# SBUF places handed over by waits at the first work on a buffer instead of common fences, and rotary keys rotated on VectorE instead of GpSimd

### What does this kernel compute?

```python
h = rms_norm(x, g_in)                       # x: 2 x 4096 x 2048
(c_q, c_kv, k_pe, z_mla, q_swa, k_swa, v_swa, z_swa, q_mem, z_mem) = split_cols(h @ w_in, IN_SIZES)
# A: latent attention, 8 heads, block-causal over 64-frame chunks
q  = rms_norm(c_q, g_q) @ w_uq              # 128 plain + 64 rotary columns per head
kv = rms_norm(c_kv, g_kv) @ w_ukv           # 128 key + 128 value columns per head
k_pe = apply_rope(k_pe, cos, sin)           # 64 rotary key columns, one set for all heads
y_mla = softmax(q_nope @ k_nope + q_pe @ k_pe) @ v * silu(z_mla)
# B: windowed attention with sinks and a bias; C: attention into 256 memory rows
y_swa = swa_attention(q_swa, k_swa, v_swa, sinks, rel_table) * silu(z_swa)
y_mem = memory_attention(q_mem, rms_norm(mem, g_mem), w_mem_kv) * silu(z_mem)
out = rms_norm(x + concat(y_mla, y_swa, y_mem) @ w_out, norm_final)
```

### What was edited?

Four things change, all of them in the planner and in the waits that it emits.

1. The epochs go. For every buffer the planner lists the earlier owners of its bytes. The first operation of each engine on the buffer (ScalarE, VectorE, GpSimd, SyncE) waits until TensorE, ScalarE and VectorE have done what the plan puts ahead of those owners' ends. Other operations carry no such wait. Lifetimes must be 1.5 us apart in the plan, and among 400 packings the one with the least tight handovers is kept.
2. The three operations of the rotary key move from GpSimd to VectorE. GpSimd has only loads left.
3. The plan starts each role at its own time (12, 19, 24, 26 us, not 9 us), adds 6 us to the two small transfers of the rotary key, so that the work behind them stands later in the lists, and charges ScalarE 1 us (0.6 us on role 3) more when it picks who copies a result out of PSUM. The look-ahead and the number of early gates per role are set anew.
4. Phase 3 takes up waiting follow-on work as it comes, not all of it before the phase begins.

```diff
-BEGIN, LATE, MB_US = 9.0, .2, 2.95
-TUNE = ((6, 6, 1.2, 3, 8, 4), (6, 0, 1.2, 3, 8, 6), (6, 0, 2.6, 4, 5, 6), (6, 2, 2.6, 4, 6, 6))
+APART = 1.5
+BEGIN, PARTED, LATE, MB_US, SWAP = 9.0, (12.0, 19.0, 24.0, 26.0), .2, 2.95, 6.0
+TUNE = ((10, 6, 1.2, 3, 7, 6, 1.0), (8, 0, 1.2, 3, 8, 6, 1.0), (10, 0, 2.6, 4, 5, 6, 1.0), (8, 2, 2.6, 4, 5, 6, 0.6))
...
-        self.busy = {e: [] for e in ENGINES}
+        self.busy = {e: [(0.0, PARTED[role])] if e in ("act", "dve") else [] for e in ENGINES}
-        self.now = BEGIN
+        self.now = PARTED[role]
-        self.ahead, self.mem, self.spread, self.nh, self.gates, self.late = TUNE[role]
+        self.ahead, self.mem, self.spread, self.nh, self.gates, self.late, self.copy = TUNE[role]
...
+            self.first[name, eng] = min(self.first.get((name, eng), (a, self.seq, op)), (a, self.seq, op))
...
-        t = self.load("sp", t, ("kw", u), "kw%d" % (u % 2), [ku, kw], 4)
+        t = self.load("sp", t, ("kw", u), "kw%d" % (u % 2), [ku, kw], 4, 0.0, SWAP)
         k = 1 if self.T[u] == 2 * c else 2
-        t = self.put("pool", max(t, self.end["cs", u]), ("rope", u), k * 2.3, [ku, kw, cs, kx, ky], 3 * k)
-        self.load("sp", t, ("ky", u), "ky%d" % (u % 2), [kx, ky], 2)
+        t = self.put("dve", max(t, self.end["cs", u]), ("rope", u), 3 * k * on_vector(c), [ku, kw, cs, kx, ky], 3 * k)
+        self.load("sp", t, ("ky", u), "ky%d" % (u % 2), [kx, ky], 2, 0.0, SWAP)
...
+        ends["act"] += self.copy
...
-        self.due(True)
         self.load_fin()
...
+            while not all(("yA", 3, u) in self.end for u in self.units_in(k)):
+                self.now = max(self.now, min(x[0] for x in self.coming))
+                self.due()
+            self.due()
...
+        self.claims = {}
+        for n in before:
+            for eng in ("act", "dve", "pool", "sp"):
+                if before[n] and (n, eng) in self.first:
+                    op = self.first[n, eng][2]
+                    t = max(span[m][1] for m in before[n])
+                    self.claims[eng, op] = max(t, self.claims.get((eng, op), 0.0))
...
-def enter(R, w, k):
-    if k >= 1:
-        for x in ("pe", "act", "dve", "pool"):
-            w.wait_ge(x, R.passed[x][k - 1])
+def claim(R, w, eng, op):
+    t = R.claims.get((eng, op), 0.0)
+    for x in ("pe", "act", "dve"):
+        w.wait_ge(x, R.passed(x, t))
...
-        if k == "epoch":
-            enter(R, w, op[1])
+        claim(R, w, "dve", op)
...
+        elif k == "rope":
...
+            w.wait_ge("dve", tick["dve"]["ku", u])
+            w.wait_ge(*landed["cs", u])
+            w.wait_ge(*landed["kw", u])
+            for p, m in (((0, 128), c),) if n == c else (((0, 64), c), ((64, 128), n)):
...
+                tt(ku[p, 0:m], ku[p, 0:m], cs[p, 0, 0:m], mult).then_inc(S["dve"], 1)
+                tt(kw[p, 0:m], kw[p, 0:m], cs[p, 1, 0:m], mult).then_inc(S["dve"], 1)
+                w.wait_ge("dve", t + 2)
+                tt(M.t["kpx%d" % u][p, 0:m], ku[p, 0:m], kw[p, 0:m],
+                                add).then_inc(S["dve"], 1)
```

More of the change, by code:

```diff
@@ L118, in __init__ @@
         self.coming = []
-        self.size, self.span = {}, {}
+        self.size, self.span, self.first = {}, {}, {}
         self.landed, self.drawn = {}, {}
         self.end = {}
-        self.ahead, self.mem, self.spread, self.nh, self.gates, self.late = TUNE[role]
+        self.ahead, self.mem, self.spread, self.nh, self.gates, self.late, self.copy = TUNE[role]
         self.copier, self.nq, self.qps, self.qp_at, self.qp_end = {}, 0, {}, [], []
@@ L144, in slot, with lives @@
         return s
-    def lives(self, on, a, b):
+    def lives(self, on, a, b, eng, op):
         for name in on:
@@ L155, in put, with load @@
         self.list[eng].append((s, self.seq, op, ticks))
-        self.lives(on, s, s + dur)
+        self.lives(on, s, s + dur, eng, op)
         self.end[op] = s + dur + LATE
         return s + dur + LATE
-    def load(self, eng, ready, op, sem, on=(), n=1, mb=0.0):
+    def load(self, eng, ready, op, sem, on=(), n=1, mb=0.0, more=0.0):
         s = self.slot(eng, ready, .06 * n if eng == "sp" else .5 * n)
@@ L168, in load @@
         d = mb * MB_US
-        t = a + (2 * d if 2 * d <= both else d + both / 2) + .1 * n
+        t = a + (2 * d if 2 * d <= both else d + both / 2) + .1 * n + more
         if mb:
             self.line[eng] = t
-        self.lives(on, s, t + 1.4)
+        self.lives(on, s, t + 1.4, eng, op)
         self.end[op] = t + 1.4
@@ L206, in pe @@
         self.list["pe"].append((self.now, self.seq, job, 1))
-        self.lives(on, self.now, self.now + cost)
+        self.lives(on, self.now, self.now + cost, "pe", job)
         self.now += cost
@@ L1176, in number @@
             self.list[eng].sort(key=lambda x: x[:2])
-        self.bound = [t for t in EPOCHS(self)]
         self.tick = {e: {} for e in ENGINES}
-        self.passed = {e: [] for e in ENGINES}
-        self.order = {}
-        self.count = {}
+        self.order, self.ticked, self.count = {}, {}, {}
         for eng in ENGINES:
-            k, at, out = 0, 0, []
+            at, self.order[eng], self.ticked[eng] = 0, [], []
             for key, _, op, ticks in self.list[eng]:
[L1185 to L1189, removed]
+                self.order[eng].append(op)
                 if op in self.drawn:
@@ L1196, in number, with passed @@
                     self.tick[eng][op] = at
[L1197 to L1200, removed]
+                    self.ticked[eng].append((key, at))
         self.place()
-    def epoch_of(self, key):
-        return sum(key >= b for b in self.bound)
+    def passed(self, eng, t):
+        return max([at for key, at in self.ticked[eng] if key < t], default=0)
     def place(self):
         names = [n for n in self.size if n in self.span]
-        ep = {n: (self.epoch_of(self.span[n][0]), self.epoch_of(self.span[n][1])) for n in names}
+        for n in names:
+            if n[:3] == "xo_":
+                self.span[n] = (self.span[n][0], self.stop)
         nbytes = {}
@@ L1213, in place @@
             nbytes[n] = (int(np.prod(shape[1:])) * (2 if dt == BF16 else 4) + 31) // 32 * 32
-        names = [n for n in names if n not in FIXED]
+        span = self.span
+        mine = [n for n in names if n not in FIXED]
         here = {n: FIXED[n] for n in FIXED if n in nbytes}
-        near = {n: [m for m in nbytes if not (ep[m][1] + 2 <= ep[n][0] or ep[n][1] + 2 <= ep[m][0])] for n in names}
+        near = {n: [m for m in names if not (span[m][1] + APART <= span[n][0] or span[n][1] + APART <= span[m][0])] for n in mine}
         rnd = np.random.RandomState(3)
-        top = None
+        best = None
         for trial in range(400):
-            c = (1, 5, 20, 60, 200)[trial % 5]
+            c = (1, 5, 20, 60, 200)[trial % 5] * 2.0
             f = 0.0 if trial < 5 else .4
-            g = {n: nbytes[n] ** (1 + trial // 5 % 2) * (ep[n][1] - ep[n][0] + c) * rnd.uniform(1 - f, 1 + f) for n in names}
+            g = {n: nbytes[n] ** (1 + trial // 5 % 2) * (span[n][1] - span[n][0] + c) * rnd.uniform(1 - f, 1 + f) for n in mine}
             at = dict(here)
-            for n in sorted(names, key=lambda n: -g[n]):
+            for n in sorted(mine, key=lambda n: -g[n]):
                 a = 0
@@ L1230, in place @@
                 at[n] = a
[L1231 to L1245, removed]
+            top = max(at[n] + nbytes[n] for n in at)
+            before = {n: [m for m in names if at[m] < at[n] + nbytes[n] and at[n] < at[m] + nbytes[m] and span[m][1] <= span[n][0]]
+                      for n in mine} if best is None or top <= SBUF1 - SBUF0 else {}
+            tight = sum(max(0.0, 8.0 - span[n][0] + max(span[m][1] for m in before[n])) for n in before if before[n])
+            key = (max(top, SBUF1 - SBUF0), tight)
+            if best is None or key < best[0]:
+                best = (key, at, before, top)
+        _, self.at, before, self.top = best
+        self.claims = {}
[5 more added lines that the diff above has]
+                    self.claims[eng, op] = max(t, self.claims.get((eng, op), 0.0))
 class Waits:
@@ L1307, in tensor @@
         k = op[0]
-        if k == "epoch":
-            continue
         for x, y in R.before.get(op, ()):
@@ L1517, in tensor @@
                 w.wait_ge(x, tick[x]["k", p, u])
-                w.wait_ge("pool", tick["pool"]["rope", u])
+                w.wait_ge("dve", tick["dve"]["rope", u])
                 w.wait_ge(*landed["ky", u])
@@ L1601, in scalar @@
         k = op[0]
-        if k == "epoch":
-            enter(R, w, op[1])
-        elif k == "sq":
+        claim(R, w, "act", op)
+        if k == "sq":
             _, u, i = op
@@ L1791, in vector @@
         k = op[0]
-        if k == "epoch":
-            enter(R, w, op[1])
-        elif k == "gain":
+        claim(R, w, "dve", op)
+        if k == "gain":
             _, u, kc = op
@@ L1865, in vector @@
             if u >= 2:
```

(28 more changed lines are left out.)

### What does the profiler show before the change?

The page is one execution under the profiler, slowest core; times in us unless marked ns, Lnnn a source line. Parts: engine busy times, 40 slices in busy tenths (PEclk is TensorE's granted clock), DMA queues, the critical chain, the costliest instruction groups (busy, mean ns, idle before and its releaser), DMA issues.

```text
span 782.3 us, 14696 instructions; the slowest of 8 cores (704.8 to 782.3 us)
## 1 busy us (share of the span) xinstructions
PE 669.4 (86%) x4259; PEld 361.2 (46%) x4259; DVE 411.3 (53%) x665; ACT 454.4 (58%) x620; POOL 60.5 (8%) x103
## 2 busy tenths in 40 slices
PE   0479988677988779388998999999999999889995
PEld 0136663333454535155553466446545634634442
DVE  0347546455563444344755576656755677734334
ACT  0334545637454547475467888888888887612221
POOL 2201221020213020101000000000000000000000
PEclk9999998999989989789999999999999999989998
DMA  8890996546766968824000000000000199223422
GB/s 210 168 211 23 215 179 108 106 82 134 180 138 121 193 128 191 168 41 85 3 0 22 1 2 17 6 2 1 22 1 2 26 205 239 72 108 115 154 108 108
DMA packets 22307, 76.19 MB, mean 97 GB/s; under 512 B 3640, under 2 KB 6712, under 8 KB 19904
## 3 DMA queue, kind: packets, MB, share of 16 engines
q0 software_dynamic: 11904, 52.21, 34.4%
q1 hardware_dynamic: 10304, 22.85, 8.7%
HBM read 111.51 MB, written 6.29 MB: 151 GB/s over the span
## 4 chain that ended last, share of the span: by engine, by line
PE 67%; DMA 9%; issue 7%; DVE 6%; ACT 6%; SPq 1%; POOL 1%; ACTq 1%; DVEq 0%; POOLq 0%
PE psd L1304 67%; DMA kw_r<-ku_r 5%; DMA xms_r<-xm 2%; ACT sq_r L1622 1%; DMA xr_r<-xu 1%; SPq L2222 1%; DVE z_r L1788 1%; DMA qv_r<-qu_r 1%; ACT pmb_r L1738 1%; ACTq L2332 1%; DVE acc_r L1788 1%; DVE qt_r L1788 1%; DVE K_r L2025 1%; ACT ze_r L1673 1%; ACT ze_r L1671 1%
## 5 line engine op out<-in xcount | busy, mean ns | idle before, releaser
L1738 ACT ACTIVATE pmb_r<-psd 128x1024 bf16<-128x1024 f32 x180 | 172.6, 1010 | 16.9 <-PE psd L1304 15.4
L1304 PE MATMUL psd<-x_r,w_r 128*128 128x512 bf16 (+1 forms) x896 | 161.3, 337 | 3.5 <-ACT pw_r L1706 2.8
L1304 PEld LDWEIGHTS psd<-x_r,w_r 128*128 128x128 bf16 x896 | 89.3, 101 | 69.1 <-issue 15.8
L1304 PE MATMUL psd<-Qn_r,K_r 128*128 128x256 bf16 (+2 forms) x496 | 107.1, 320 | 0.2 <-ACT rim_r L1598 0.2
L1304 PE MATMUL psd<-pmb_r,V_r 128*128 128x256 bf16 (+2 forms) x496 | 91.4, 318 | 0.1
L1788 DVE TENSOR_TENSOR p_r<-pmb_r,pmb_r 128x1024 bf16<-128x1024 bf16 x80 | 54.6, 689 | 62.0 <-ACT pmb_r L1738 51.8
L1622 ACT ACTIVATE sq_r<-xr_r 128x1024 bf16<-128x1024 bf16 (+1 forms) x49 | 48.1, 989 | 31.3 <-PE psd L1304 16.0
L1788 DVE TENSOR_TENSOR qt_r<-qt_r,sq_r 128x1024 bf16<-128x1024 bf16 (+1 forms) x63 | 39.8, 631 | 49.2 <-ACT sq_r L1622 26.8
L1304 PEld LDWEIGHTS psd<-pmb_r,V_r 128*128 128x128 bf16 x496 | 48.0, 98 | 28.5 <-issue 0.6
L1304 PEld LDWEIGHTS psd<-Qn_r,K_r 128*128 128x128 bf16 x496 | 40.9, 98 | 41.2 <-issue 29.8
L1304 PE MATMUL psd<-Qp_r,kpy_r 64*128 64x256 bf16 (+2 forms) x248 | 55.5, 319 | 2.1 <-DVE K_r L2025 1.6
(11 more groups left out here) (158 smaller groups left out, 882.2 us busy)
## 6 DMA issues: line engine op xcount, KB each, us to landing
w_r<-wti POOLq DMA_DIRECT2D x28, 512.0 KB, 11.7
xr_r<-xu POOLq DMA_DIRECT2D x12, 1024.0 KB, 12.6
wo_r<-wo POOLq DMA_DIRECT2D x4, 2048.0 KB, 21.5
xo_r<-xo SPq DMA_DIRECT2D x6, 1024.0 KB, 5.9
out<-xo_r SPq DMA_DIRECT2D x10, 512.0 KB, 2.7
xs_r<-xu POOLq DMA_DIRECT2D x4, 1024.0 KB, 16.4
w_r<-wmk POOLq DMA_DIRECT2D x8, 512.0 KB, 8.9
wkv_r<-wkv POOLq DMA_DIRECT2D x4, 512.0 KB, 18.9
```

The source lines that it names most:

```text
L1304: return e.matmul(out, lhsT=l, rhs=r, start=s0, stop=s1, skip_group_check=True)
L1738: e.activation(out=M.t[R.ring("pmb", n)][:, :, 0:c], in_=M.two(R.bank["front", n][0], c), func=AF.Exp, scale=MLA_SCALE).then_inc(S["act"], 1)
```

### How long did it take before?

| | us |
|---|---|
| time, median of 3 runs | 792.78 (786.42 to 800.12) |
| profiled execution: its time | 783.89 |
| its span, core 5 (role 3), the slowest | 782.3 |
| other cores: role 3 / role 2 / role 1 / role 0 | 777.7 / 769.0, 760.9 / 754.0, 757.9 / 706.0, 704.8 |

### Did it help?

Change in run time: -5.0%.

The changed kernel took 748.93 us (median of 4 runs), the kernel before 789.6 us (median of 4). The ratio is 0.9503, with a 95% interval from 0.9397 to 0.9609: about 5% faster.

The account below looks back on a forecast made before the run. TensorE bounds the kernel but idles in phase 1. On core 5, 26 us of idle regained, a few more from clock, less 2 for rotations: 782 becomes about 754; timed runs lie 1% higher, so 758 us, range 738 to 780.

Parts of the forecast that it names:

- The idle comes from the fences: Core 5, 100 to 360 us: fences leave TensorE idle 54 us, of which the prediction took 26 us back.
- the fuller clock: Core 5: less TensorE idle was to bring a few us more through a higher granted clock.
- The 4 us that it added: Whole kernel: timed runs lie about 1% over the profiled one, so 754 us on core 5 became 758 us.
- Because GpSimd, held by the late swap, holds all others: Phase 1: GpSimd waited 38.7 us for the rotary key's swap; fences made every engine wait for GpSimd.
- the swap's 37 us of the chain: Core 5: the rotary key's small swap held 4.7% of the chain that ended last, its issue another 1.0%.
- The rotations cost VectorE 2 us net: Core 5: rotations add about 2 us per unit, nine units, to half-busy VectorE; the sum loses 2 us.
- The road to the other side: VectorE waits in order for the swap, blocking copies and squares, 4 us per unit: about 820 us; slower by over 2%, 0.05.
- Core 6 gains about 8 us and caps the sum: Core 6, swap only 0.9% of its chain, span 757.9 us: gains perhaps 8 us, nearly slowest, capping the gain.

### Why was the prediction right in time and mostly wrong about the road?

The prediction said 758 us, between 738 and 780; measured are 748.93, and 742.4 on core 5, for which its sum gave 754 out of 782.

**The main cause.** The kernel became faster because ScalarE and VectorE no longer wait at every 2 us of the plan for all that the other engines, TensorE above all, had been given up to then. With only the fences replaced by waits at the first work on a buffer, the kernel took 750.24 us, 0.9545 [0.9507, 0.9583] of the kernel before; the whole change took 748.93, or 0.9503. With the fences' waits put back for ScalarE and VectorE alone it took 780.58 us (0.9953); put back for GpSimd and SyncE alone, 750.93 (0.9586). That the waits on TensorE are the larger part is read from the trace and by difference: fences that look at GpSimd alone cost 10.6 us, and no run tells TensorE's share from what ScalarE and VectorE ask of each other.

**How the fences cost.** At the start of phase 1 VectorE's multiplication by the gain stood 5.73 us, and ScalarE's square 5.17 us, behind 16 matmuls that neither needs; then TensorE stood 2.13 us for that multiplication. With the fences back on ScalarE and VectorE alone the same three waits were 6.46, 5.91 and 2.14 us; with only the fences replaced 61 matmuls ran there in one piece. Over the first 360 us of core 5 the squares stood 28.9 us behind matmuls and the gains 15.1; both rows are gone after. The rows fit this reading: a fence turns each slip of one engine against the plan into a stop of those that had work ready, and what they then deliver late stops the first engine in turn. The late issue of loads is a consequence: the last load of x started at 253.8 us in place of 283.2 with only the fences replaced, and fencing the loads' own engines cost nothing that could be measured.

**"The idle comes from the fences": right, and its size came close in part by luck.** The prediction took back 26 of 54 us of TensorE's idle time on core 5 between 100 and 360 us, and no row gave that share. Ahead of attention's first product with V, the mark for the end of phase 1, the trace has for the kernel before and the changed one (window, length, TensorE's busy time first):

```profile
0.00:415.70 415.70, 323.75 (x2056) 183.61 (x2057) 197.13 (x368) 209.27 (x312) 58.42 (x99) 0.93 0.62 127
```

```profile
0.00:385.50 385.50, 317.76 (x2056) 180.72 (x2057) 206.83 (x396) 207.25 (x315) 38.88 (x72) 0.95 0.68 137
```

The idle time fell by 24.2 us, and the busy time of the same 2056 matmuls by 6.0, at a mean granted clock of 0.95 against 0.93: the fuller clock to which the prediction gave no number, and its sum some 4 us. But 7.9 of the 24.2 us lie ahead of 100 us, where it had counted nothing. And with only the fences replaced the idle time fell by 31.6 us and the stretch by 38.0, so the fences were worth more than the 26 us, and other parts of the change gave some back. The 4 us that it added because the timed runs lay 1% above the profiled one had no ground: the kernel before had medians of 784.0 to 787.5 us in the later groups, against 783.89 profiled.

**"Because GpSimd, held by the late swap, holds all others": this is the step that failed, in its size.** It took the waits that ended in the rotation on GpSimd (18.6 us in two waits of VectorE) and the swap's 37 us of the chain as the sign of that road. Adding only GpSimd's fence to the kernel with first-work waits cost 10.6 of the 37 us, though ScalarE and VectorE then stood 39.1 and 26.4 us behind the rotation on core 5. With GpSimd's count taken out of the full fences for seven of nine units of role 3, the kernel before took 782.3 us, 0.994 [0.9907, 0.9972]: 4 to 5 us, while ScalarE's squares stood 40.5 us behind matmuls in place of 28.9. That run kept the longest stall, 12.0 us of VectorE behind one of the last two rotations and 11.1 of TensorE behind VectorE, so it does not price the whole road; as an estimate, that is some 16 us if those 11 came back whole, still under half of the 37. A wait for several semaphores is put down to the one that came last, so a row that names GpSimd did not say that the others would have let the engine go.

**"The rotations cost VectorE 2 us net": too small.** At equal plan numbers of before, moving the rotation from GpSimd to VectorE made the kernel 10.0 us slower (750.24 to 760.26 us, intervals apart). With the new numbers the medians differ by 8.4 us in the same direction (740.56 against 748.93), across groups whose intervals overlap. The operations themselves are faster on VectorE, so it is not their length. The likely reason is that VectorE takes its list in order and waits for the swap: 48.8 us on core 5 with the old numbers, 15.8 with the new ones. GpSimd waited as well, 81.4 us in six waits with only the fences replaced, without such a price. The move also reorders the plan, and no run separates the two. The road to the other side that the prediction named, VectorE blocked by the swap, fits this, and was smaller than the gain.

The Trainium skill, GPSIMD Engine Reference, section Engine selection, advises VectorE for elementwise work on a tile, GpSimd being about 2 times slower with two inputs. The durations here roughly agree: the final addition, mostly of 128 x 256, took a median of 722 ns on GpSimd and 425 ns on VectorE, 1.7 times. The time of the kernel goes the other way, which fits a choice that set who waits more than how long the work takes.

The Trainium skill, Perfetto Trace Analysis, section Tensor Engine Instruction, says that VectorE, ScalarE and GpSimd take their queues strictly in order. The row of 48.8 us agrees as far as it goes: VectorE sat idle in front of the rotation, with copies and gains behind it in the list.

**The plan's new numbers** were given no share of their own. With the rotation on GpSimd and first-work waits they brought 9.7 us, together with the new way of phase 3 to take up waiting work (750.24 to 740.56). On core 5 phase 1 did not shrink by them (the first product with V at 377.7 us without, 381.0 with); what did was the gap between attention's last product with V and the output projection: 642.6 to 648.6 us without them, of which TensorE waited 5.4 for attention's last sum, and 645.8 to 645.9 with. That points at the part which takes up waiting work as it comes; it was not run by itself. On core 2, one of the slowest cores without them, they also bring the first product with V from 406.3 to 401.2 us. So the new numbers and the move to VectorE about cancel, which is why the fences alone about equal the whole.

**"Core 6 gains about 8 us and caps the sum": right for the fences, and undone by the plan's numbers.** With only the fences replaced core 6 took 749.0 us, 8.9 less than before, and with core 2 it was the slowest, while the role 3 cores took 745.5 and 742.9. With the new numbers as well it took 732.9, and 735.5 in the changed kernel, where the slowest core was again of role 3, at 746.6. Of the some 12 us by which core 5 ended below the sum, 9.7 came behind the first product with V (7.5 up to the output projection and 2.2 after its start), where the sum had nothing, and about 2 from the clock in phase 1. Role 2 gained most: 49.9 us on core 3 (769.0 to 719.1) and 39.4 on core 7; the fences alone brought 43.9 and 34.9.

Not settled: which of the waits on TensorE, ScalarE and VectorE cost most, what full fences without GpSimd would take, which of the plan's numbers matters, what the move of the rotation does under fences, and why role 2 gained more than role 3.

### What carries over to other kernels?

In a program laid out ahead of time, make an engine wait for the buffers that it takes over, not for the plan's clock: a common fence stops whoever has work ready for whoever is late, and here the fences cost 37 us of 788 more than waits at the first work on each buffer. Try a short operation that depends on a small, late transfer on the engine with the least work behind it, even if that engine is slower at it: here this was worth 10.0 us. When a row says that engine X released a wait on a fence, take X out before you price it, and out of all of its waits, the longest above all: the next engine may have been just as late.

### What was not expected of the hardware?

On core 5 the swap, in pieces of 16 and 32 KB, from SBUF to SBUF, landed in 1.8 us at best and 12.7 at worst, in the kernel before and in the changed one, with a median of 4.3 and 5.9 us. Where TensorE stood idle for 15.5 of 60 us (300 to 360 us before), its granted clock was 0.89; where it stood 2.9 (the same window after), 1.00. Its busy time on core 5 fell from 669.4 to 660.7 us for the same 4259 matmuls, so 8.7 of the 39.9 us came back through the matmuls themselves, 6.0 of them ahead of the first product with V.
